# An expert loop of 32 experts: four column tiles for blocks of up to 32 tokens, a loop over pairs of experts, and other places and another order for the weight chunks

**Profiler page.** How to read it: one execution, slowest core, us unless ns; L and a number is a source line. 1 busy time by engine, 2 the same in 40 slices (tenths; PEclk the granted TensorE clock), 3 DMA queues, 4 the chain that set the end, 5 groups by cost and what they waited for, 6 DMA issues and landing times.

```text
span 1386.7 us, 19122 instructions
## 1 busy us (share of the span) xinstructions
PE 1317.4 (95%) x6216; PEld 565.2 (41%) x6217; DVE 317.6 (23%) x722; ACT 215.6 (16%) x397; POOL 14.5 (1%) x41
## 2 busy tenths in 40 slices
PE   5999999997999999999999999999999999999995
PEld 1887767763333333333333333333333332333332
DVE  1144221324222112211222122211222111221213
ACT  1122221102111111111111111111111111111112
POOL 3000000000000000000000000000000000000000
PEclk9999999998799999999999999999999999999998
DMA  9996434434789995489999999999999999999960
GB/s 342 291 375 204 152 122 182 182 137 182 281 352 417 417 419 199 172 349 420 418 417 417 417 419 419 417 419 416 417 419 418 419 418 417 416 417 419 419 250 30
DMA packets 108130, 464.91 MB, mean 335 GB/s; under 512 B 15652, under 2 KB 35240, under 8 KB 72232
## 3 DMA queue, kind: packets, MB, share of 16 engines
q1 hardware_dynamic: 107128, 462.49, 84.3%
q0 software_dynamic: 496, 1.26, 0.3%
q10 hardware_dynamic: 480, 0.79, 0.2%
HBM read 463.47 MB, written 1.05 MB: 335 GB/s over the span
## 4 chain that ended last, share of the span: by engine, by line
PE 68%; SPq 16%; DMA 11%; issue 2%; DVE 1%; ACT 1%; DVEq 0%; ACTq 0%
PE SC L1136 23%; SPq L498 14%; PE PJ L1175 11%; DMA stage<-in_exp_w_dram 10%; PE PJ L673 8%; PE SC L1097 3%; PE PJ L1082 3%; PE PJ L679 3%; PE PJ L931 2%; PE PT L1106 2%; PE OB L729 1%; PE OB L1106 1%; PE SC L849 1%; DMA xres<-in_x_dram 1%; PE PJ L1090 1%
## 5 line engine op out<-in xcount | busy, mean ns | idle before, releaser
L1136 PE MATMUL SC<-stage 128*64 128x512 f32 x2240 | 496.3, 596 | 23.4 <-DMA stage<-in_exp_w_dram 13.4
L1136 PEld LDWEIGHTS SC<-stage 128*64 128x64 f32 x2240 | 160.9, 137 | 357.2 <-issue 312.6
L1175 PE MATMUL PJ<-stage 128*64 128x512 f32 x1120 | 249.6, 598 | 0.0
L1175 PEld LDWEIGHTS PJ<-stage 128*64 128x64 f32 x1120 | 77.5, 137 | 170.5 <-issue 170.5
L1777 DVE TENSOR_SCALAR stage<-SC 128x512 f32<-128x512 f32 x35 | 24.2, 692 | 527.2 <-PE SC L1136 527.2
L673 PE MATMUL PJ<-nT,stage 128*128 128x256 f32 x512 | 115.8, 385 | 2.2 <-DVE nT L1485 2.2
L673 PEld LDWEIGHTS PJ<-nT,stage 128*128 128x128 f32 x512 | 97.1, 192 | 24.0 <-issue 11.1
L1387 ACT ACTIVATE stage<-stage 128x512 f32<-128x512 f32 x35 | 22.0, 629 | 396.2 <-DVE stage L1777 396.2
L1097 PE MATMUL SC<-stage 32*64 32x512 f32 x288 | 73.0, 626 | 0.0
L1082 PE MATMUL PJ<-ntok,stage 128*64 128x512 f32 x288 | 69.8, 606 | 0.0
L1393 ACT ACTIVATE stage<-PJ 128x512 f32<-128x512 f32 x35 | 20.9, 597 | 293.6 <-PE PJ L1175 293.6
(11 more groups left out here) (320 smaller groups left out, 770.2 us busy)
## 6 DMA issues: line engine op xcount, KB each, us to landing
stage<-in_exp_w_dram SPq DMA_DIRECT2D x384, 1024.0 KB, 19.3
stage<-in_ada_w_dram SPq DMA_DIRECT2D x24, 1024.0 KB, 10.9
stage<-in_w_in_dram SPq DMA_DIRECT2D x19, 1024.0 KB, 9.7
stage<-in_w_out_dram SPq DMA_DIRECT2D x4, 1024.0 KB, 4.9
stage<-in_w_in_dram SPq DMA_DIRECT2D x8, 256.0 KB, 5.0
stage<-in_w_up_nsa_dram SPq DMA_DIRECT2D x1, 2048.0 KB, 9.0
stage<-in_w_up_ml_dram SPq DMA_DIRECT2D x1, 2048.0 KB, 7.9
xres<-in_x_dram SPq DMA_DIRECT2D x1, 1024.0 KB, 16.0
```

The source lines that it names most:

```text
L1136: last = mm(bank[64 * half:64 * half + 64, :], xgT[:, k % 4, k // 4, :], weights(k, q * D + half * HD, q * D + (half + 1) * HD), start=Fal ...
L1175: last = mm(YB[64 * half:64 * half + 64, :], actT[:, k % 4, k // 4, :], weights(ch, (k % 2) * D + half * HD, (k % 2) * D + (half + 1) * HD ...
```

**Old kernel.**

| | us |
|---|---|
| median of 3 runs | 1387.96 (1387.67 to 1388.63) |
| time of the profiled execution | 1388.45 |
| its span | 1386.7 |
| TensorE busy (PE) | 1317.4 (95%) |
| VectorE busy (DVE) | 317.6 (23%) |
| ScalarE busy (ACT) | 215.6 (16%) |
| first expert product (L1136), 2240 instructions | 496.3 |
| second expert product (L1175), 1120 instructions | 249.6 |
| expert weights, 384 transfers of 1024 KB | 19.3 from issue to landing (median) |
| HBM read | 463.47 MB, 335 GB/s over the span |

**Reference program.**

```python
def moe_ffn(x, w_router, b_router, w1, b1, w2, b2):
    ...
    logits = (xt @ w_router + b_router).astype(jnp.float32)
    top_v, top_i = lax.top_k(logits, TOP_K)
    gate = jax.nn.softmax(top_v, axis=-1)
    ...
    def expert_block(args):
        xb, e = args
        hcat = xb @ w1[e] + b1[e]
        glu = jnp.minimum(hcat[:, :D_EXPERT], SWIGLU_LIMIT)
        lin = jnp.clip(hcat[:, D_EXPERT:], -SWIGLU_LIMIT, SWIGLU_LIMIT)
        act = glu * jax.nn.sigmoid(SWIGLU_ALPHA * glu) * (lin + 1.0)
        return act @ w2[e] + b2[e]

    y_rows = lax.map(expert_block, (x_rows, blk_expert)).reshape(P, D)
    y_rows = y_rows * row_gate[:, None].astype(y_rows.dtype)
    y = jax.ops.segment_sum(y_rows, row_tok, num_segments=T + 1)[:T]
    return y.reshape(B, S, D)

def reference(x, c, ...):
    ...
        n = rms_norm(h, norm1_g[layer]) * (1.0 + sc1) + sh1
        mix = token_mixer(n, ...)
        h = h + (1.0 + gt1) * mix
        n = rms_norm(h, norm2_g[layer]) * (1.0 + sc2) + sh2
        h = h + (1.0 + gt2) * moe_ffn(n, router_w[layer], router_b[layer], exp_w1[layer], exp_b1[layer],
                                      exp_w2[layer], exp_b2[layer])
    return rms_norm(h, final_g)
```

**Patch.**

- A block of up to 32 tokens (narrow) is gathered twice, in columns 0 to 31 and again in 32 to 63. Its products run in four column tiles of 32: the first product gives each tile one quarter of the output's columns (two groups of 256, one of glu and one of lin), the second gives two tiles to each half of the columns, one for even and one for odd chunks of k, and their two sums are added when the result is added to the tokens. Blocks with more tokens (wide) keep two tiles of 64, with the columns laid out in quarters too. TensorE takes the way by a branch on the token count; a table tells which list of slots the next block uses.
- The loop of TensorE covers two experts in place of four.
- w2 chunks have two places each, for even and odd experts, and w1 chunks one. The loads of an expert start with w2, ahead of its w1: SyncE's loop loads w1 of expert e and then w2 of expert e + 1.

The tables, the lists, the products and the loads, with the parts left out that only rename:

```diff
@@ -116,9 +116,8 @@
     MOE0 = at_
     PER_E = KD + KD // 2
 
-    SPAN = RING + EXTRA
-    TURN = next(n for n in range(1, NE) if PER_E * n % SPAN == 0)
-    assert PER_E == RING and MOE0 % RING == 0 and NE % TURN == 0
+    NARROW = SLOTS // 2
+    assert PER_E == RING and MOE0 % RING == 0 and NE % 2 == 0 and EXTRA == PER_E - KD
 
     with ExitStack() as ctx:
...
@@ -249,12 +250,13 @@
         gatesT = view("m", T, NE)
         rank = view("m", TT * (NE + 1)).rearrange("p (s e) -> p s e", s=TT)
         gate = view("m", TT * NE).rearrange("p (s e) -> p s e", s=TT)
-        iota_f = view("m", NBLK * 2 * SLOTS).rearrange("p (b a n) -> p b a n", b=NBLK, a=2)
+        iota_f = view("m", 2 * NBLK * SLOTS).rearrange("p (i n) -> p i n", n=SLOTS)
         top8 = sb("top8", [P, TT, 8])
         idx8 = sb("idx8", [P, TT, 8], U32)
         idxf = sb("idxf", [P, TT, 8])
         cnt_t = sb("cnt_t", [1, NE], I32)
-        next_t = sb("next_t", [1, 2, NBLK * NE], I32)
+        next_t = sb("next_t", [1, NBLK * NE], I32)
+        hot_t = sb("hot_t", [1, NBLK * NE], I32)
         blk_t = sb("blk_t", [1, NE + 1], I32)
         early_t = sb("early_t", [1, NE], I32)
...
@@ -288,18 +290,18 @@
         nmax = piece(TT)
 
         PJ = [psum("PJ0"), psum("PJ1")]
-        SC = [psum("SC0"), psum("SC1")]
+        HH = ctx.enter_context(nc.psum_tensor("SC", [P, 2, 512], F32))
+        SC = [HH[:, 0, :], HH[:, 1, :]]
         PT = [psum("PT0"), psum("PT1")]
         OB = [psum("OB0"), psum("OB1")]
 
         ACC = [[PT[0], PT[1]], [OB[0], OB[1]]]
-        HG, HL = SC
         XB, YB = PJ
 
 
         arrived = [sem(f"arrived{i}") for i in range(RING)]
 
-        arrived_odd = [sem(f"arrived_odd{i}") for i in range(RING)]
+        arrived_odd = {i: sem(f"arrived_odd{i}") for i in range(KD, PER_E)}
         ring_free = sem("ring_free")
         ada_chunk = sem("ada_chunk")
         mix_chunk = sem("mix_chunk")
...
@@ -479,15 +481,19 @@
                     with eng.If(cnt > b * SLOTS):
                         body(e, eng.snap(before + (b + 1)), b)
 
-        def slot_of(e, ch):
-
-            return (PER_E * e + ch) % SPAN
+        def slot_of(odd, ch):
+
+            return ch + (EXTRA if odd and ch >= KD else 0)
+
+        def arrival(odd, ch):
+
+            return arrived_odd[ch] if odd and ch >= KD else arrived[ch]
 
 
         @block.sync
         def _(sp):
-            def expert_chunk(e, e_mod, ch):
-                slot = slot_of(e_mod, ch)
+            def expert_chunk(e, odd, ch):
+                slot = slot_of(odd, ch)
                 if ch < KD:
                     src = exp_w1[bass.ds(e, 1), ch * P:(ch + 1) * P, :].rearrange("a p n -> p a n")
                     dst = ring[:, slot:slot + 1, :]
...
@@ -495,7 +501,7 @@
                     r0 = (ch - KD) * 2 * P
                     src = exp_w2[bass.ds(e, 1), r0:r0 + 2 * P, :].rearrange("a (k p) n -> p (a k) n", p=P)
                     dst = ring[:, slot, :].rearrange("p (k n) -> p k n", n=D)
-                sp.dma_start(dst, src).then_inc((arrived, arrived_odd)[e_mod % 2][ch], 16)
+                sp.dma_start(dst, src).then_inc(arrival(odd, ch), 16)
 
             sp.dma_start(craw[0:KD, :], c.rearrange("a (k p) -> (a k) p", p=P)).then_inc(c_in, 16)
             for item in order:
...
@@ -545,37 +551,32 @@
 
 
             sp.wait_ge(mix_chunk, KD // 2)
-            for ch in range(EXTRA // 2, EXTRA):
+            for ch in range(PER_E - EXTRA // 2, PER_E):
                 expert_chunk(1, 1, ch)
             sp.wait_ge(table_done, 1)
-            for ch in range(EXTRA // 2):
+            for ch in range(KD, PER_E - EXTRA // 2):
                 expert_chunk(1, 1, ch)
 
-            def later_chunks(e, e_mod, chunks, after):
-
-
+            def later_chunks(e, odd, second):
 
                 prev = sp.value_load(blk_t[0:1, bass.ds(e, 1)], min_val=1, max_val=NBLK * NE)
                 earlier = sp.value_load(early_t[0:1, bass.ds(e, 1)], min_val=0, max_val=NBLK * NE)
-                for ch in chunks:
-                    old = ch + PER_E * (after + 1) - SPAN
-                    if old == KD - 1:
+                for ch in range(PER_E if second else KD):
+                    if ch == KD - 1:
                         sp.wait_ge(h_psum, prev)
-                    elif old == PER_E - 1:
+                    elif ch == PER_E - 1:
                         sp.wait_ge(y_psum, prev)
                     else:
-                        sp.wait_ge(ring_free, earlier * (PER_E - 2) + (old if old >= KD else old + 1))
-                    expert_chunk(e + after, e_mod + after, ch)
-
-            with sp.Fori(0, NE // TURN - 1) as turn:
-                for j in range(1, TURN + 1):
-                    later_chunks(turn * TURN + j, j, range(EXTRA, PER_E), 0)
-                    later_chunks(turn * TURN + j, j, range(EXTRA), 1)
-
-            for e in range(NE - TURN + 1, NE):
-                later_chunks(e, e % TURN, range(EXTRA, PER_E), 0)
-                if e < NE - 1:
-                    later_chunks(e, e % TURN, range(EXTRA), 1)
+                        sp.wait_ge(ring_free, earlier * (PER_E - 2) + (ch if ch >= KD else ch + 1))
+                    if ch < KD:
+                        expert_chunk(e, odd, ch)
+                    else:
+                        expert_chunk(e + 1, 1 - odd, ch)
+
+            with sp.Fori(0, NE // 2 - 1) as pair:
+                for j in range(2):
+                    later_chunks(pair * 2 + (j + 1), 1 - j, True)
+            later_chunks(NE - 1, 1, False)
             for s in range(TT):
...
@@ -646,7 +647,11 @@
                 pool.dma_start(wgate[:, :, 24:32], w_in[:, C_IF:C_IF + 8].rearrange("(k p) n -> p k n", p=P)).then_inc(gate_w_in, 16)
 
             pool.wait_ge(merged_done, 1)
-            pool.iota(iota_f, pattern=[[SLOTS, NBLK], [0, 2], [1, SLOTS]], base=0, channel_multiplier=0,
+            pool.iota(iota_f[:, 0:NBLK, :], pattern=[[SLOTS, NBLK], [1, SLOTS]], base=0, channel_multiplier=0,
+                      allow_small_or_imprecise_dtypes=True).then_inc(iota_made, 1)
+
+            pool.iota(iota_f[:, NBLK:, :].rearrange("p b (a n) -> p b a n", a=2),
+                      pattern=[[SLOTS, NBLK], [0, 2], [1, NARROW]], base=0, channel_multiplier=0,
                       allow_small_or_imprecise_dtypes=True).then_inc(iota_made, 1)
             pool.dma_start(wr, router_w.rearrange("(k p) n -> p k n", p=P)).then_inc(router_w_in, 16)
...
@@ -1090,14 +1095,24 @@
                     last = tr(YB[:, m * P:(m + 1) * P], xg[:, m * P:(m + 1) * P], ident[:, :])
                 last.then_inc(xg_turned, 1)
 
-            def bias():
-
-                for q, bank in enumerate((HG, HL)):
-                    for half in range(2):
-                        last = mm(bank[64 * half:64 * half + 64, :], sel_e[:, :],
-                                  b1all[:, q * D + half * HD:q * D + (half + 1) * HD],
-                                  start=True, stop=False, tile_position=(0, 64 * half), skip_group_check=True)
-                last.then_inc(biased, 1)
+            def quarter(rows, q):
+
+                return rows.rearrange("p (g q n) -> p g q n", g=2, q=4)[:, :, q, :]
+
+            def hidden(wide, lhs, rows, **flags):
+
+                for q in range(4):
+                    if wide:
+                        half, j = divmod(q, 2)
+                        out_, at = HH[64 * half:64 * half + 64, j, :], (0, 64 * half)
+                    else:
+                        out_, at = HH[32 * q:32 * q + 32, 0, :], (0, 32 * q)
+                    last = mm(out_.rearrange("p (g n) -> p g n", g=2), lhs[:, 0:SLOTS if wide else NARROW],
+                              quarter(rows, q), tile_position=at, skip_group_check=True, **flags)
+                return last
+
+            def bias(wide):
+                hidden(wide, sel_e, b1all, start=True, stop=False).then_inc(biased, 1)
 
             def add_block(tiles):
 
@@ -1110,37 +1125,67 @@
 
 
             pe.wait_ge(moe_in, 16 * 3)
-            bias()
             pe.wait_ge(gatesT_done, 1)
             gather(1)
+            pe.wait_ge(table_done, 1)
+            cnt0 = pe.value_load(cnt_t[0:1, 0:1], min_val=1, max_val=T)
+            with pe.If(cnt0 > NARROW):
+                bias(True)
+            with pe.Else():
+                bias(False)
             pe.wait_ge(xg_copied, 1)
             turn_gathered()
 
-            def expert_block(turn, e_mod, num):
-
+            def expert_block(pair, odd, num, cnt, b):
+
+                after = pe.value_load(next_t[0:1, bass.ds(b * NE + (pair * 2 + odd), 1)], min_val=1, max_val=NBLK * NE - 1)
+                next_hot = pe.value_load(hot_t[0:1, bass.ds(after, 1)], min_val=0, max_val=2 * NBLK - 1)
                 pe.wait_ge(xgT_scaled, num)
 
                 def chunk_arrived(ch):
 
-                    seen = (e_mod // 2 + 1) * 16 + (0 if e_mod % 2 else per_slot[ch])
```

(136 more changed lines are left out.)

**Effect.** The kernel needs nearly the same time, 0.47% less.

| | us |
|---|---|
| median after, 5 runs | 1382.43 (1378.83 to 1384.34) |
| median before, 5 runs | 1387.96 (1387.67 to 1390.41) |
| ratio | 0.9953, interval 0.9935 to 0.9972 |
| profiled execution after, its span | 1383.61, 1381.8 |
| TensorE busy | 1157.1 (before 1317.4) |

A forecast was written before the change was run, and what follows sets the result against it. Transfers were taken to bound the expert loop; last landing 1341 - 43 + 22 = 1320 us, then a tail of 1 to 2 and 26 to 30 us, and 1.3 us between span and time: 1348 us, range 1332 to 1366.

The forecast's parts named there:

- a stop of 43 us: Expert loop, 520 to 600 us: transfers stand, put down to two experts with two blocks each meeting a full ring.
- TensorE starved from the second expert on, so the 43 us go: Expert loop: narrow blocks, 13.9 + 7.1 us become about 10.5, leave TensorE waiting for transfers, removing 43 us without them.
- two stops of 7.5 us: Experts with two blocks: next expert's w1 waits for the second block; 7.5 us each, 22 us for three in all.
- The share of narrow blocks: Expert loop: about half of the blocks have up to 32 tokens, as 1024 assignments over 32 experts average 32.
- One place for w1: Experts with two blocks: w1 of the next expert waits for the second block, 7.5 us each, 22 us for three.
- the last landing: End of the transfers: the last chunk lands at 1341 before, 1341 - 43 + 22 = 1320 after.
- The end: Tail after the last landing: the last chunk's products, 1 to 2 us, and 26 to 30 us, instead of 46.
- The rival: Expert loop: often waiting TensorE gets a lower clock, 17 wide blocks add 71 us: 1419 us; any slower outcome given 0.04.

**Why the prediction was wrong.**

The forecast was 1348 us, 40 us faster, from the view that narrow blocks keep TensorE ahead of the transfers and so let a stop of 43 us shrink to 15. It took 1382.4 us. The direction was right, the size seven times too large.

**The step that failed** is "TensorE starved from the second expert on, so the 43 us go". These are the 43 us in which the transfers stand between 520 and 600 us, as TensorE has not yet freed the places in the ring. The forecast counted on two stops of 7.5 us instead, 15 us; between 520 and 600 us the transfers stood 41.5 us. With this, and a third stop of 9 us where 7.5 were counted, the last chunk landed at about 1349 us and not at 1320: 29 of the 34 us that were missed.

**The main cause.** The change put two register loads, one with the other's result as its index, at the head of every TensorE block, and branches beside them. They are not hidden: ahead of each new expert's first product TensorE stands idle for 2.2 to 4.2 us, 101.7 us in all between 400 and 1300 us, against 7.5 before. With only those two loads moved to a place where the sequencer waits anyway, the changed kernel took 1362.5 us in place of 1382.4; with only two such loads added, the kernel before took 1420.2 in place of 1388.0. The forecast had no term for them. It read the diff for products and transfers, and took a block at 27.8 us for the new kernel too. With every block of the changed kernel made wide, one took 30.1 to 30.5 us, as long as the 30.1 us in which an expert's twelve chunks arrive: a wide block catches up nothing, and six of the first seven experts are wide. The share of narrow blocks was not what failed: 23 of the 35 blocks are narrow, more than the half that was assumed, but most of them come where the transfers set the time.

The gaps cost time only where TensorE sets it. With the tokens beyond 64 of each expert left out, so that no expert has a second block, the kernel kept its gaps (102.9 us between 400 and 1300), yet the transfers ran at 418 GB/s from 500 to 1290 us, and it took 1333 us (one run).

The loads are not all of it. With them moved, 1362.5 us lies in the forecast's range of 1332 to 1366, but the stop was still 27.6 us and not 15: these 12.6 us are most of the 14 us that then remain.

**Where the saving of the narrow blocks went.** From the first product of the first block to that of the seventh expert's second block it was 232.4 us before (357.31 to 589.75) and 236.2 after (358.15 to 594.30). In that way stand one whole narrow block and a narrow second block, 21 us, and three shorter biases of 0.9 us. Against it stand 15.5 us of new gaps (16.9 against 1.4 over six) and some 11 us of lower clock: the first products of five blocks took 15.7 for 13.95, 10.0 for 7.07, 16.7 for 14.0 and so on, and a second product 9.7 for 8.7. That adds up to about 3 us later; measured are 3.8. So the transfers, which wait for the places that this block frees, resumed no earlier, and the time without them between 520 and 600 us stayed at 41.5 us against 43. With the loads moved it was 27.6.

**The new places.** One place for w1 was to cost 7.5 us for each expert with two blocks. For the last but one expert the transfers stand for 9 us, from 1320 to about 1329; for the other two this was not told apart from the stop of 41.5 us. The forecast's sum went by the last landing and gave the order of the loads no price of its own: the last but one expert's first product now waits for all twelve chunks, not eight. Places, order and the loop over two, put alone into the kernel before, made it 11.6 us slower (1399.6 us), all of it there: that first product ended at 1313.2 in place of 1301.1 us, and the rest took 85.5 us as ever. In the changed kernel it ended at 1313.4. The chunk before these twelve was used at 1280.6 us and twelve take 30.1, so by this estimate the last of them came at about 1310.7, and most of the 12 us is the order here too.

**The end.** From the last first product to the end of the span it is 26.2 us, as forecast (26 to 30). But the forecast let only 1 to 2 us pass between the last landing and that point, and it was 6.6: behind 1313.4 us TensorE waits for no chunk, so it sets the time there, with one more gap of 3.1 us and a first product of 8.8 for 7.07 us. From the end of the last but one expert's first product to the end of the span it is 1381.8 - 1313.4 = 68.4 us against 85.6: 17 us less by two narrow blocks. So the measured outcome is this: 12 us later at that point, 17 us less behind it, 5 us gained.

| kernel | us | ratio to before |
|---|---|---|
| before | 1388 | 1 |
| new places, order and loop alone | 1399.6 | 1.0077 (1.0060 to 1.0094) |
| with branches, tables and loads too, all blocks wide | 1448.5 | 1.0432 (1.0415 to 1.0449) |
| with the narrow products: the change | 1382.4 | 0.9953 (0.9935 to 0.9972) |
| and the two loads moved | 1362.5 | 0.9815 (0.9799 to 0.9832) |

Read in this order, the places cost 12 us, the control of the two paths 49, and the narrow products give back 66. In another order the shares could differ; of the 49, the two loads alone cost the kernel before 32. The quarter layout of the wide products is in the 49 too, but a wide first product takes 14.00 us with it and 13.95 without.

**The rival.** A lower clock for a TensorE that often waits was named as the strongest other way, with 71 us. It is there (PEclk 0.87 between 700 and 800 us, 0.50 in the 4 us behind a gap of 3.7), but there the transfers run at 418 GB/s as before and set the time. Where TensorE sets it, it took back some 11 of the 21 us that the narrow blocks save, as read from the lengths of the products; it was not tried by itself. With the two loads alone in the kernel before, gaps of about 1.8 us brought a lower clock once between 400 and 1300 us.

What is left open: with the loads moved 51.0 us of idle time for nothing remain, 1.9 us an expert. Whether it is the branches, the longer way through two paths, or that a narrow second product gives the sequencer less time (the gap is 3.7 us behind one of 3.64 us, 2.6 behind one of 7.09), was not told apart. What the places are worth beside the narrow path was not measured either, since the loop over four experts brought idle time of its own, 8.5 to 13.6 us a turn.

**What to carry to other kernels.**

A table lookup in a control path has a price on the engine that reads it: put register loads where the sequencer waits for a semaphore anyway, and look for new idle time "issue" ahead of the first instruction behind a branch or a loop's head. When two rates are close (28.1 against 30.1 us here), a microsecond or two for each turn changes which of them sets the time, so sum a turn with its control before calling one side starved. Where a buffer is loaded in another order, follow the last expert to see which chunk now arrives last.

**What the runs showed of the hardware.**

- Two dependent register loads at the head of a block left TensorE idle for about 1.8 us (2.15 us once in four experts), where it was 0.2 to 0.7. The Trainium skill gives about 0.6 us as the floor of a tensor_load (DMA: Bandwidth & Descriptors, section Latency and other measured facts). Two register loads at that figure would be 1.2 us, as an estimate; the added gap here is about 1.6 us, and the measurement decides.
- A loop over four experts with both paths went with 91 instruction packets and 8.5 to 13.6 us idle at the head of each turn; the loop over two experts had 17 packets and no more than 4.2 us, the loop over four with one path 18 packets and at most 0.7 us. That the code is fetched anew in each turn is read from this.
- The granted clock fell to 0.50 behind idle gaps of TensorE of 2.9 and 3.7 us in the changed kernel, but a first product behind a gap of 2.2 us, and one behind 3.3 us, ran at full length (14.00 us).
- Four column tiles of 32 halved the products as their number says: the first 13.9 to 7.07 us, the second 7.09 to 3.64 us, at the full clock.
